# First attention: three projection quarters a step in six steps, then four transforms a step in seven

## The edit

The 18 quarters of the projection that are left at step 0 are placed three a step in steps 0 to 5, one in each place, instead of four a step in steps 0 to 3 and two in step 4. The 28 other pieces are placed four a step in steps 6 to 12 (one, one and two in the three places), instead of one in step 4, three in step 5, four in steps 6 to 8 and three in steps 9 to 12. The convolutions of VectorE follow the quarters: `convs` lists for each step those before and those behind the split of the next weights, and the split of the last of these weights moves from step 2 to step 3 on ScalarE and VectorE.

```diff
--- before.py
+++ after.py
@@ -481,15 +481,18 @@
 
 
         HY_AHEAD = 6
-        plan = {n: ([("hy", HY_AHEAD + 4 * n)], [("hy", HY_AHEAD + 4 * n + 1)], [("hy", HY_AHEAD + 4 * n + i) for i in (2, 3)])
-                for n in range(4)}
+        HY_STEPS = (4 * mixed[3].slots - HY_AHEAD) // 3
+        plan = {n: tuple([("hy", HY_AHEAD + 3 * n + i)] for i in range(3)) for n in range(HY_STEPS)}
         plan[0][2].insert(0, ("angle", 0))
         plan[2][2].insert(0, ("angle", 1))
-        plan[4] = [("hy", 22)], [("hy", 23)], uses1[0:1]
-        at = 1
-        for n in range(5, len(steps1)):
+        convs = {n: ([], []) for n in range(HY_STEPS)}
+        for jj in range(HY_AHEAD // 2, 2 * mixed[3].slots):
+            n, where = divmod(2 * jj + 1 - HY_AHEAD, 3)
+            convs[n][where == 2].append(jj)
+        at = 0
+        for n in range(HY_STEPS, len(steps1)):
             plan[n] = [], [], []
-            for where in (0, 1, 2, 2) if 6 <= n <= 8 else (0, 1, 2):
+            for where in (0, 1, 2, 2):
                 plan[n][where].extend(uses1[at:at + 1])
                 at += 1
         assert at >= len(uses1)
@@ -1685,8 +1688,8 @@
                     oroots1(hd - 1)
                 if n in (1, 3):
                     sine(n // 2)
-                if n < 3:
-                    split_hi(mixed[3].slot0 + 3 + n)
+                if n in (0, 1, 3):
+                    split_hi(mixed[3].slot0 + (3, 4, None, 5)[n])
                 eng.wait_ge(S("turns1").sem, n + 1)
                 if q == 0:
                     eng.wait_ge(S("values1").sem, max(0, hd))
@@ -2533,12 +2536,14 @@
                     inverse_root()
                 if hd and q == 3:
                     head1(hd - 1)
-                if n < 5:
-                    hy_conv(2 * n + 3)
-                if n < 3:
-                    split_lo(mixed[3].slot0 + 3 + n)
-                if n < 4:
-                    hy_conv(2 * n + 4)
+                if n < HY_STEPS:
+                    for jj in convs[n][0]:
+                        hy_conv(jj)
+                if n in (0, 1, 3):
+                    split_lo(mixed[3].slot0 + (3, 4, None, 5)[n])
+                if n < HY_STEPS:
+                    for jj in convs[n][1]:
+                        hy_conv(jj)
                 if n in (0, 2):
                     filter_angle(n // 2)
                 for use in plan[n][2]:
```

## The program it belongs to

```python
p_lat = a_lat @ mix_w_in[e] + mix_b_in[e]
q_l = _axial_rope(_split_q(p_lat), row, col)
k_l, v_l = _split_kv(p_lat[..., KV_START:HY_START])
...
att_l = _diff_post(_diff_attn_blocked(q_l, k_all, v_all, lam), subln_g[e], lam_init)
hy_l = _hyena(p_lat[..., HY_START:], hy_conv_w[e], hy_conv_b[e], _hyena_filter(seq_len, *filt), hy_bias[e])
y_lat = jnp.concatenate([att_l, hy_l], axis=-1) @ mix_w_out[e] + mix_b_out[e]
```

## Baseline

| what | value |
| --- | --- |
| time, median of 3 runs | 2499.32 us (2497.37 to 2500.63) |
| the profiled execution | 2497.65 us, span 2495.9 us |
| TensorE matmul busy | 2433.6 us, 98% of the span |
| VectorE busy | 1708.5 us, 68% |
| ScalarE busy | 991.9 us, 40% |
| chain that ended last | PE 80%, DVE 11%, ACT 3%, issue 3%, DMA 2% |

### Profiler output for the unedited kernel

One profiled execution on the slowest core, in us unless ns is written; L12 is line 12 of the kernel. 1 busy time (PEld: TensorE's weight loads), 2 busy tenths in 40 slices (PEclk: granted clock), 3 DMA queues, 4 the chain that ended last, 5 costly groups with the idle time before them and its releaser, 6 DMA issues.

```text
span 2495.9 us, 28198 instructions
## 1 busy us (share of the span) xinstructions
PE 2433.6 (98%) x11057; PEld 1952.2 (78%) x11057; DVE 1708.5 (68%) x2247; ACT 991.9 (40%) x1332; POOL 164.0 (7%) x236
## 2 busy tenths in 40 slices
PE   7999899999999999999999999999999999999998
PEld 4876368888888888888778788888877787888887
DVE  7985687865658955668987785554699876733334
ACT  4244334522423522333855443122348554421221
POOL 0100240000000000000000000000001000000000
PEclk9999999999999999999999999999999999999999
DMA  8431003555552454553211235554532112223222
GB/s 331 174 115 59 17 30 119 191 182 202 177 208 82 161 182 164 173 174 125 91 62 56 79 107 163 175 185 150 178 120 78 53 47 85 101 78 117 87 89 86
DMA packets 67291, 315.42 MB, mean 126 GB/s; under 512 B 7223, under 2 KB 14775, under 8 KB 45144
## 3 DMA queue, kind: packets, MB, share of 16 engines
q1 hardware_dynamic: 41816, 221.34, 25.6%
q0 software_dynamic: 25344, 92.29, 11.5%
HBM read 311.50 MB, written 2.10 MB: 126 GB/s over the span
## 4 chain that ended last, share of the span: by engine, by line
PE 80%; DVE 11%; ACT 3%; issue 3%; DMA 2%; SPq 0%; POOL 0%; DVEq 0%; ACTq 0%
PE psum L780 22%; PE psum L782 22%; PE psum L781 22%; PE psum L1286 3%; PE psum L1011 2%; PE psum L1271 1%; DVE w_lo L2081 1%; DMA big<-in_ada_first 1%; PE psum L1067 1%; PE psum L1157 1%; PE psum L954 1%; DMA w_raw<-in_w 1%; PE psum L1342 1%; ACT w_hi L1468 1%; DVE cols L2404 1%
## 5 line engine op out<-in xcount | busy, mean ns | idle before, releaser
L2081 DVE TENSOR_TENSOR w_lo<-w_raw,w_hi 128x2048 fp32r<-128x2048 f32 (+1 forms) x192 | 419.0, 2183 | 320.7 <-ACT w_hi L1468 318.2
L780 PE MATMUL psum<-x_hi,w_hi 128*128 128x512 f32 x1568 | 617.0, 393 | 7.4 <-DVE w_lo L2081 5.3
L782 PE MATMUL psum<-x_hi,w_lo 128*128 128x512 f32 x1568 | 610.3, 389 | 0.0
L781 PE MATMUL psum<-x_lo,w_hi 128*128 128x512 f32 x1568 | 610.1, 389 | 0.0
L1468 ACT ACTIVATE w_hi<-w_raw 128x2048 fp32r<-128x2048 f32 (+1 forms) x192 | 350.5, 1825 | 490.2 <-DMA w_raw<-in_w 489.5
L781 PE MATMUL psum<-hidden_lo,w_hi 128*128 128x512 f32 (+1 forms) x971 | 375.4, 387 | 0.0
L780 PEld LDWEIGHTS psum<-x_hi,w_hi 128*128 128x128 f32 x1568 | 294.4, 188 | 73.4 <-DVE w_lo L2081 8.9
L780 PE MATMUL psum<-hidden_hi,w_hi 128*128 128x512 f32 (+1 forms) x907 | 351.2, 387 | 0.0
L782 PE MATMUL psum<-hidden_hi,w_lo 128*128 128x512 f32 (+1 forms) x907 | 350.5, 386 | 0.0
L781 PEld LDWEIGHTS psum<-x_lo,w_hi 128*128 128x128 f32 x1568 | 294.4, 188 | 63.6 <-issue 3.1
L782 PEld LDWEIGHTS psum<-x_hi,w_lo 128*128 128x128 f32 x1568 | 294.3, 188 | 61.3
(11 more groups left out here) (496 smaller groups left out, 3440.8 us busy)
## 6 DMA issues: line engine op xcount, KB each, us to landing
w_raw<-in_w SPq DMA_DIRECT2D x160, 1024.0 KB, 4.9
ada_w<-in_ada POOLq DMA_DIRECT2D x158, 512.0 KB, 3.9
w_raw<-in_w SPq DMA_DIRECT2D x32, 704.0 KB, 4.0
big<-in_ada POOLq DMA_DIRECT2D x18, 512.0 KB, 5.4
big<-in_ada_first SPq DMA_DIRECT2D x8, 1024.0 KB, 13.0
extra<-in_w_uq SPq DMA_DIRECT2D x8, 384.0 KB, 3.2
residual<-in_xT SPq DMA_DIRECT2D x2, 1024.0 KB, 6.8
cond_row<-in_c_row SPq DMA_DIRECT2D x4, 512.0 KB, 4.7
```

Of the source, the lines that this page charges most:

```text
L780: mm(o, w_h, x_h, start=first, stop=False)
L781: mm(o, w_h, x_l, start=False, stop=False)
L782: return mm(o, w_l, x_h, start=False, stop=last)
L2081: v.tensor_tensor(wl[:, r, 0:n], raw[:, r, 0:n], wh[:, r, 0:n].bitcast(f32), ALU.subtract).then_inc(w_split.sem, 1)
```

## Timing with the edit

Slower: a run takes 0.51% more time than it did.

The changed kernel takes 2513.04 us (median of four runs, 2508.58 to 2515.15) against 2499.98 us before: slower by 13.1 us, a ratio of 1.0051 with a 95% interval of 1.0038 to 1.0064. The forecast was 2503 us.

What follows compares the result with a forecast made beforehand. TensorE was taken as the bound in steps 0 to 4 and as starved later, its work unchanged, so only idle time and clock count: -4 + 3 + 6.4 + 1.4 - 3 = +3.8 us, 2503 us, range 2493 to 2510.

Steps and rivals of the forecast that it cites:

- the right mechanism: Steps 9 and 10: VectorE reads third-place taps only after its combine, in step 10 also after the reciprocal; 6.4 us loss.
- The wait of step 10: Third-place taps of step 10: today's 3.08 us wait behind the combine plus the 3.36 us reciprocal, 6.4 us lost.
- two new waits where a projection tile ends in the first place of a step: Steps 1 and 3: ScalarE reads bank 7 only behind the first exponential; two waits like the 1.44 us one, 3 us.
- two gains that were set against the loss: First attention: 4 us back from idle time and clock around step 5, about 3 us in the last three steps.
- Four microseconds were to come back around step 5: Three quarters replace three short turns, so the wait before the sum of squares mostly goes: 4 us of idle and clock.
- a gain of 4 and a loss of 3: Gain of 4 us around step 5; loss of 3 us where tiles end in steps 1 and 3.
- The last three steps were to absorb 3 us: Last three steps of the first attention, which wait on VectorE and GpSimd, take back about 3 us.
- the clock: Loss of 0.11 x 12.8 = 1.4 us with the taps, if the clock falls as in 290 to 305 us.

## Review

### Why the prediction was wrong

The forecast of 2503 us had the right sign and, for the filter taps, the right mechanism, and was less than a third of the size: slower by 3.8 us where 13.1 were measured, outside its range of 2493 to 2510.

**The main cause.** The eight filter taps moved from three steps (four, three and one of them) into two steps of four. TensorE writes a tap into the one bank that all these pieces share, and VectorE has to read it before the next can start. In the third place of a step that read stands behind VectorE's combine of the softmax, and in step 10 behind a reciprocal of 3.35 us as well. TensorE waited 3.68 us in step 9 and 6.42 us in step 10 for these reads, and with the sum of squares between them 11.0 us, where the corresponding waits had come to 3.9 us before (0.85 and 3.08). With the taps alternated with products that ScalarE reads, two taps a step and none in a third place, the same number of pieces a step took 2499.63 us, as much as before the change (ratio 0.9997, 0.9987 to 1.0006). With only the late steps rearranged as in the change and the early ones left alone, the kernel took 2509.55 us (1.0025 to 1.0055).

**What held.** The wait of step 10 was forecast at 6.4 us, from the tap wait of 3.08 us and the reciprocal of 3.36 us, and came to 6.42 us: the 3.08 us were one wait for VectorE to read a tap behind its combine, and the reciprocal came on top, so this is no luck (with the reciprocal moved behind the taps the wait was 3.04 us). It stood for the whole net cost of the taps, and there it was nearly right too: the new waits in step 9 (3.68 and 0.90 us), left out, are about as long as the 3.9 us that went, also left out, and the net is 7.1 us. The forecast also named two new waits where a projection tile ends in the first place of a step; they came, with 1.91 and 0.55 us. A tile ends in the first place of step 5 as well, which the forecast left out; TensorE did not wait there.

**The step that failed: two gains that were set against the loss.** Four microseconds were to come back around step 5, and three in the last steps; neither did.

- Around step 5, three quarters did take the place of three short transposes, and the sum of squares behind them ran at the full clock (1.10 us for 2.05). But it still waited 0.92 us (0.79 before), and the four transposes, now together in step 6, waited 3.4 us in all, 2.37 of them at one place (2.1 before), and brought the low clock with them: a granted clock of 0.83 from 245 to 260 us after, where 230 to 245 us had 0.77 before. The weak spot moved by one step. Up to step 9, the spread of the quarters cost 1.3 us, where a gain of 4 and a loss of 3 had been forecast.
- The last three steps were to absorb 3 us. From the transposes of step 13 to the first inverse transform, they took 27.3 us (340.81 to 368.12) after and 26.6 us (329.79 to 356.35) before; with only the late steps rearranged they took 26.2 us. TensorE was idle there for 4.1 us before and after alike: it came late, and its waits did not get shorter. The 0.7 us more are busy time, at a clock of 0.61 from 351.6 to 356.0 us.

The wait of 2.37 us has a reason that the forecast did not see. Behind the sum of squares ScalarE takes a root, loads the table of its exponential again (1.28 us), and reads bank 7 only behind that exponential:

```profile
238.91 1.28 ACT L1612 ACT_TABLE_LOAD   x1 [1.46 <-DVE cols L2407]
240.20 0.90 ACT L1612 ACTIVATE extra<-psum,cols 128x768 f32<-128x768 f32 x1
...
241.22 0.60 ACT L1651 ACTIVATE ring_f<-psum 128x512 f32<-128x512 f32 x1
```

From the start of the piece in the first place of step 6 to the end of that read it is 4.2 us in both kernels. Before, the piece was a spectrum product of 2.41 us, and the next one waited just 0.61 us; now it is a transpose of 0.63 us, and the next one waits 2.37 us.

**A term that was too small: the clock.** 1.4 us were allowed for it. From the transposes of step 0 to the first inverse transform, TensorE's busy time grew by 3.1 us for the same 649 products, at a mean granted clock of 0.93 for 0.97; a pair of score products took 2.08 us behind the long wait and 1.02 us at the full clock. The new waits where tiles end were over-counted, on the other hand: 3 us forecast, 2.5 us measured, against 2.2 us of such waits that went, which the forecast did not set against them. Added up, that stretch lost 8.1 us of idle time, 7.1 of them at the taps, and 3.1 us to the clock, 11.2 us in all. The forecast's 3.8 us, without the two gains of 7 us, with 0.7 more for the taps, 1.7 more for the clock and 2.7 less for the tiles, comes to 10.5 us.

**Order alone does not mend it.** With the reciprocal moved behind the taps the long wait fell to 3.04 us, but 2.19 us came back a step later, and the kernel took 2510.38 us. With the taps read ahead of both combine and reciprocal, the waits at the taps fell from 11.0 to 3.4 us, 3.23 us came back a step later, and the kernel took 2508.97 us. VectorE's maxima for the next step slid back by what the taps had gained, the exponentials followed, and the next read of the bank came behind those. What helps is less VectorE work between two reads, as with the alternated pieces.

The Trainium skill says under Perfetto Trace Analysis, Optimization Strategy, that in a kernel whose most-contended engine changes over time, interleaving those regimes may improve performance. The runs agree for these pieces: pieces that VectorE reads next to pieces that ScalarE reads took 2499.63 us, and in blocks of their own kind 2513.04 us.

What stays open: behind the first attention the changed kernel took another 2.4 us more in its one profile (2142.0 us for 2139.6). This is not shown to come from the change: the kernel with the alternated pieces took 2143.6 us there and was no slower than before in all. The spread of the quarters was not run without some rearrangement of the late steps, so its 1.3 us rest on one profile of each of two kernels. That the kernel with the alternated pieces matches the one before does not show the spread to be free: it also has shorter waits around its last taps than the kernel before (0.78 and 0.81 us for 0.85 and 3.08), and took 191.5 us for the same 649 products where that one took 193.3, so such a cost may hide there.

### What to carry to other kernels

Filler work spread evenly by count is even only if the pieces ask the same of the engine that empties the buffer: here VectorE, which also had a 3.35 us reciprocal in that step, got four pieces to read in it. Before pieces are sent through one bank, walk down the reader's own order between two reads and add it up (here a read of 0.69 us, sums of 1.3 us, the combine of 2.1 us and the reciprocal); what TensorE has no other work for in that time is the wait. And set no gain against a loss from a stretch in which TensorE waits for other engines: here those waits moved along with it.

### What the hardware showed that was not expected

The granted clock did not need a long wait to fall. In the kernel whose taps were read ahead of the combine, TensorE waited just 1.58, 0.90 and 0.93 us around the taps, and still ran the scores behind the last tap at the lower of its two levels (2.07 us a pair for 1.02; 1.2 GHz for 2.4). Its busy times from 290 to 305 us (stretch and its length, then PE, PEld, DVE, ACT and POOL, then the granted clock):

```profile
290.00:305.00 15.00, 14.02 (x30) 5.50 (x29) 10.94 (x16) 4.75 (x8) 0.00 (x0) 0.74 0.18 56
```

With the taps alternated with spectrum products, and four waits of 0.75 to 0.81 us in steps 9 and 10, the same stretch:

```profile
290.00:305.00 15.00, 13.70 (x39) 6.26 (x40) 11.20 (x14) 7.06 (x14) 2.53 (x2) 1.00 0.19 70
```

So TensorE was busy for 14.02 us with 30 products at 0.74, and for 13.70 us with 39 at 1.00: busy time alone hides what the clock costs. Why the clock fell in the one and not in the other is not shown: the two kernels differ in the pieces of these steps too. The Trainium skill describes something like it in TensorE: Matmul & The Clock Gate, A second HAM failure mode: psum-queue depth-cycling, for bf16 products that cycle through PSUM banks: short idle times between groups of products make the clock swing between its two levels. Here the products are float32, and no run tells whether it is the same effect.
